# Turning three groups of mixed heads and three columns of the residual by 32x32 block transposes and moved blocks

**Trace summary.** How to read it: one execution, slowest core, us unless ns; L and a number is a source line. 1 busy time by engine, 2 the same in 40 slices (tenths; PEclk the granted TensorE clock), 3 DMA queues, 4 the chain that set the end, 5 groups by cost and what they waited for, 6 DMA issues and landing times.

```text
span 2050.7 us, 23289 instructions
## 1 busy us (share of the span) xinstructions
PE 1994.3 (97%) x8777; PEld 1618.6 (79%) x8777; DVE 1543.5 (75%) x1640; ACT 1083.0 (53%) x1381; POOL 238.8 (12%) x473
## 2 busy tenths in 40 slices
PE   3999999999999999999999999999999999999998
PEld 1777568888788888887788888888888888888887
DVE  7989876767887887867556656656697887978875
ACT  3333535544555655555666755555455655655554
POOL 0000012001103112030100100000003113031130
PEclk9999999999999999999999999999999999999999
DMA  9999998879756657575556555466656667566573
GB/s 400 405 401 376 348 376 296 302 262 316 235 190 208 232 196 232 199 267 165 179 179 199 172 193 174 157 188 211 217 195 215 223 202 231 186 207 233 195 253 116
DMA packets 201498, 488.61 MB, mean 238 GB/s; under 512 B 17680, under 2 KB 24272, under 8 KB 192304
## 3 DMA queue, kind: packets, MB, share of 16 engines
q1 hardware_dynamic: 184784, 461.15, 65.1%
q0 software_dynamic: 15440, 22.57, 3.7%
q10 hardware_dynamic: 1168, 3.46, 0.4%
HBM read 461.94 MB, written 4.19 MB: 227 GB/s over the span
## 4 chain that ended last, share of the span: by engine, by line
PE 85%; DVE 6%; DMA 6%; ACT 2%; issue 1%; ACTq 0%; DVEq 0%
PE ps L614 21%; PE ps L615 20%; PE ps L616 20%; PE ps L644 7%; PE ps L645 7%; PE ps L646 7%; DVE scr L1653 3%; DMA raw<-in_fnet_w 2%; DMA raw<-in_w_mod 2%; DVE w_low L1640 2%; DMA raw<-in_w_mlp_in 1%; DVE scr L1668 1%; ACT w_high L1141 1%; PE ps L796 0%; PE ps L755 0%
## 5 line engine op out<-in xcount | busy, mean ns | idle before, releaser
L1270 ACT ACTIVATE w_high<-raw 128x1024 fp32r<-128x1024 f32 x392 | 414.4, 1060 | 400.7 <-PE ps L616 204.8
L1843 DVE TENSOR_TENSOR w_low<-raw,w_high 128x1024 fp32r<-128x1024 f32 x392 | 477.8, 1221 | 163.3 <-ACT w_high L1270 157.1
L1640 DVE TENSOR_TENSOR w_low<-raw,w_high 128x1024 fp32r<-128x1024 f32 x320 | 386.8, 1221 | 236.3 <-ACT w_high L1141 235.7
L1141 ACT ACTIVATE w_high<-raw 128x1024 fp32r<-128x1024 f32 x320 | 333.3, 1056 | 377.4 <-PE ps L616 260.5
L614 PE MATMUL ps<-w_high,u_high 128*128 128x512 f32 x1152 | 449.9, 391 | 0.7 <-DVE u_low L2250 0.7
L616 PE MATMUL ps<-w_high,u_low 128*128 128x512 f32 x1152 | 448.8, 390 | 0.0
L615 PE MATMUL ps<-w_low,u_high 128*128 128x512 f32 x1152 | 448.8, 390 | 0.0
L614 PE MATMUL ps<-w_high,h_both 128*128 128x512 f32 x896 | 357.8, 399 | 8.0 <-DVE w_low L1640 6.4
L616 PE MATMUL ps<-w_high,h_both 128*128 128x512 f32 x896 | 351.5, 392 | 0.0
L615 PE MATMUL ps<-w_low,h_both 128*128 128x512 f32 x896 | 351.4, 392 | 0.0
L560 POOL DMA_DIRECT2D extra<-scr x384 | 187.7, 497 | 1099.8 <-DVE scr L1957 977.2
(11 more groups left out here) (236 smaller groups left out, 1784.3 us busy)
## 6 DMA issues: line engine op xcount, KB each, us to landing
raw<-in_w_mod SPq DMA_DIRECT2D x96, 1024.0 KB, 7.3
raw<-in_w_mlp_in SPq DMA_DIRECT2D x64, 1024.0 KB, 5.7
raw<-in_w_mlp_out SPq DMA_DIRECT2D x64, 1024.0 KB, 5.2
raw<-in_w_up SPq DMA_DIRECT2D x64, 1024.0 KB, 5.3
raw<-in_w_down SPq DMA_DIRECT2D x64, 1024.0 KB, 5.2
raw<-in_w_in SPq DMA_DIRECT2D x48, 1024.0 KB, 5.1
raw<-in_fnet_w SPq DMA_DIRECT2D x16, 1024.0 KB, 7.0
raw<-in_w_out SPq DMA_DIRECT2D x16, 1024.0 KB, 5.1
```

The costliest lines, as they stand in the source:

```text
L1141: eng.activation(w_high[:, h % LEAD, :], raw[:, slot, (h % 2) * 2 * CW:(h % 2 + 1) * 2 * CW], ACT.Copy).then_inc(high_ready, 1)
L1270: eng.activation(ring(w_high, h % LEAD, 1 if part == 3 else 2), raw_blocks(slot, kind, part), ACT.Copy)\
L1640: eng.tensor_tensor(w_low[:, h % LEAD, :], raw[:, slot, piece], w_high[:, h % LEAD, :].bitcast(f32), ALU.subtract).then_inc(raw_used if h ...
L1843: eng.tensor_tensor(ring(w_low, h % LEAD, count), raw_blocks(slot, kind, part), ring(w_high, h % LEAD, count).bitcast(f32), ALU.subtract). ...
```

**Timings so far.**

- time, median of 3 runs: 2056.41 us (2053.42 to 2060.05)
- profiled execution: time: 2052.5 us
- profiled execution: span: 2050.7 us
- PE (TensorE) busy: 1994.3 us, 97%
- DVE (VectorE) busy: 1543.5 us, 75%
- ACT (ScalarE) busy: 1083.0 us, 53%
- POOL (GpSimd) busy: 238.8 us, 12%
- share of PE in the chain that ended last: 85%
- granted TensorE clock, mean: 0.992

**Computes.**

```python
def rmsnorm(x, g):
    xf = x.astype(jnp.float32)
    var = jnp.mean(xf * xf, axis=-1, keepdims=True)
    return (xf * lax.rsqrt(var + EPS) * g.astype(jnp.float32)).astype(x.dtype)

def head_rmsnorm(o, g):
    of = o.astype(jnp.float32)
    of = of * lax.rsqrt(jnp.mean(of * of, axis=-1, keepdims=True) + EPS)
    b, h, s, d = o.shape
    of = jnp.transpose(of, (0, 2, 1, 3)).reshape(b, s, h * d)
    return (of * g.astype(jnp.float32)).astype(o.dtype)

def second_block(x, g_attn, w_in, b_f, g_out_sb, g_out_fox, w_out, g_mlp, w_up, w_down, g_final):
    o0 = 3 * W_SB
    o1 = o0 + 3 * W_FOX
    for l in range(DEPTH):
        h = rmsnorm(x, g_attn[l])
        proj = jnp.einsum('bsd,de->bse', h, w_in[l])
        qa = split_heads(proj[..., 0:W_SB], N_HEADS_SB)
        ka = split_heads(proj[..., W_SB:2 * W_SB], N_HEADS_SB)
        va = split_heads(proj[..., 2 * W_SB:o0], N_HEADS_SB)
        qf = split_heads(proj[..., o0:o0 + W_FOX], N_HEADS_FOX)
        kf = split_heads(proj[..., o0 + W_FOX:o0 + 2 * W_FOX], N_HEADS_FOX)
        vf = split_heads(proj[..., o0 + 2 * W_FOX:o1], N_HEADS_FOX)
        f_logit = proj[..., o1:].astype(jnp.float32) + b_f[l].astype(jnp.float32)
        log_f = jnp.transpose(jax.nn.log_sigmoid(f_logit), (0, 2, 1))

        o_sb = stick_breaking_attention(qa, ka, va)
        o_fox = forgetting_attention(qf, kf, vf, log_f)
        mixed = jnp.concatenate([head_rmsnorm(o_sb, g_out_sb[l]),
                                 head_rmsnorm(o_fox, g_out_fox[l])], axis=-1)
        x = x + jnp.einsum('bse,ed->bsd', mixed, w_out[l])

        h2 = rmsnorm(x, g_mlp[l])
        u = jax.nn.relu(jnp.einsum('bsd,df->bsf', h2, w_up[l]))
        x = x + jnp.einsum('bsf,fd->bsd', u * u, w_down[l])
    return rmsnorm(x, g_final)
```

**Modification.** Mixed heads of groups 0 to 2: VectorE transposes the 32x32 blocks of `normed` in slot 20 of the next group's loop, GpSimd issues 16 DMAs that move the blocks, and ScalarE and VectorE take the high and low parts from SBUF in slot 2 of the loop after that (behind half 1 of the output projection for group 2). Residual columns 0 to 2: the same, with the block transposes behind halves 14, 19 and 24 of the output projection and the takes behind halves 19, 24 and 29. The last group and the last column are turned on TensorE as before. The diff, with the new functions that it calls:

```diff
--- before.py
+++ after.py
@@ -117,7 +117,7 @@
 
 SLOTS = {5: (("z", 0),), 7: (("z", 1), ("mid", 0)), 10: (("z", 2), ("mid", 1), ("out", 0)),
          13: (("z", 3), ("mid", 2), ("out", 1)), 15: (("mid", 3), ("out", 2)), 18: (("out", 3),),
-         21: (("turn", 0),), 23: (("turn", 1),)}
+         20: (("blocks", 0),)}
 
 LAST_SLOTS = {0: (("z", 0),), 1: (("z", 1),), 2: (("mid", 0),), 3: (("z", 2), ("mid", 1), ("out", 0)),
               5: (("z", 3), ("mid", 2), ("out", 1)), 7: (("mid", 3), ("out", 2)), 8: (("out", 3),),
@@ -126,7 +126,9 @@
 LOW_ROW = 32
 SPLIT_ROWS = LOW_ROW + HEADS
 
-PLAIN_TURNS = {15: 0, 17: 1, 25: 2}
+MIXED_TAKE, LAST_MIXED_TAKE = 2, 1
+X_BLOCKS = {14: 0, 19: 1, 24: 2}
+X_TAKES = {19: 0, 24: 1, 29: 2}
 
 SEVEN, EIGHT, DOWN = range(3)
 PAIRS = HALVES // 2
@@ -321,6 +323,8 @@
         stage = scr[:, 0:TT * CW]
         heads = scr[:, TT * CW:2 * TT * CW].rearrange("p (t n) -> p t n", t=TT)
         normed = scr[:, 2 * TT * CW:3 * TT * CW].rearrange("p (t n) -> p t n", t=TT)
+        mixed_blocks = scr[:, 3 * TT * CW:4 * TT * CW]
+        mixed_exchanged = scr[:, 2 * TT * CW:3 * TT * CW]
         zs = extra[:, 0:768].rearrange("p (b n) -> p b n", b=2)
         ew = extra[:, 768:1536].rearrange("p (b n) -> p b n", b=2)
         gate_rows = extra[0:2 * HEADS, 1024:1024 + 2 * SEQ]
@@ -374,6 +378,8 @@
         hms_ready, hsd_ready, mixed_ready = sem("hms_ready"), sem("hsd_ready"), sem("mixed_ready")
         m_posed, m_high, m_low = sem("m_posed"), sem("m_high"), sem("m_low")
         final_gained = sem("final_gained")
+        m_blocks, m_exchanged = sem("m_blocks"), sem("m_exchanged")
+        x_blocks, x_exchanged = sem("x_blocks"), sem("x_exchanged")
         sums_ready, combined, first_copied = sem("sums_ready"), sem("combined"), sem("first_copied")
         tokens_summed, combos_high, combos_low = sem("tokens_summed"), sem("combos_high"), sem("combos_low")
         xs_kept, xs_back = sem("xs_kept"), sem("xs_back")
@@ -579,6 +585,20 @@
                         eng.dma_start(qk_moved[q * BLOCK:(q + 1) * BLOCK, a * RUN:(a + 1) * RUN],
                                       stage[a * BLOCK:(a + 1) * BLOCK, q * RUN:(q + 1) * RUN])\
                            .then_inc(a_exchanged_pool, 16)
+                if m >= 3 and m % 2:
+                    eng.wait_ge(m_blocks, m // 2)
+                    for a in range(QUADS):
+                        for q in range(QUADS):
+                            eng.dma_start(mixed_exchanged[q * BLOCK:(q + 1) * BLOCK, a * RUN:(a + 1) * RUN],
+                                          mixed_blocks[a * BLOCK:(a + 1) * BLOCK, q * RUN:(q + 1) * RUN])\
+                               .then_inc(m_exchanged, 16)
+            for j in range(NC - 1):
+                eng.wait_ge(x_blocks, j + 1)
+                for a in range(QUADS):
+                    for q in range(QUADS):
+                        eng.dma_start(exchanged[q * BLOCK:(q + 1) * BLOCK, a * RUN:(a + 1) * RUN],
+                                      blocks[a * BLOCK:(a + 1) * BLOCK, q * RUN:(q + 1) * RUN])\
+                           .then_inc(x_exchanged, 16)
             for n in range((QUARTERS - 1) * NC):
                 if n == (QUARTERS - 1) * NC - 2:
                     eng.wait_ge(combined, (4 + 6) * 8)
@@ -1021,8 +1041,6 @@
                 e = ew[:, n % 2, :]
                 if n:
                     eng.wait_ge(mid_taken, n) if g < 2 or n == 2 * GH else eng.wait_ge(probs_ready, n)
-                if g and i == 0:
-                    eng.wait_ge(m_low, TT * g)
                 bank = side(2)
                 if g < 2:
                     eng.wait_ge(mid_in, n + 1)
@@ -1064,7 +1082,8 @@
 
             def attention(g, jobs):
                 for job, i in jobs:
-                    {"z": scores, "mid": middle, "out": weigh_values, "turn": turn_mixed}[job](g, i)
+                    if job != "blocks":
+                        {"z": scores, "mid": middle, "out": weigh_values, "turn": turn_mixed}[job](g, i)
 
             for n in range(3 * GROUPS):
                 if n < 2:
@@ -1103,13 +1122,7 @@
                 if hh == 7:
                     t.add("summed")
                 attention(GROUPS - 1, LAST_SLOTS.get(y, ()))
-                if y in PLAIN_TURNS:
-                    j = PLAIN_TURNS[y]
-                    eng.wait_ge(summed, t.c["summed"] - (y == 15))
-                    if j == 0:
-                        eng.wait_ge(o_taken, GROUPS * GH)
-                        eng.wait_ge(m_low, TT * GROUPS)
-                    plain_turn(TT * j, TT * j + TT)
+            t.add("norm", TT * (NC - 1))
             t.add("stage", TT * NC)
             up_columns(turn_end=True)
             fast_down(0, plain=True)
@@ -1185,7 +1198,7 @@
 
                 j, tt = divmod(i, TT) if at is None else at
                 t.add("norm")
-                eng.wait_ge(n_posed, t.c["norm"])
+                eng.wait_ge(n_posed, t.c["norm"] - t.c["not_posed"])
                 for b in range(4):
                     k = 4 * j + b
                     last = eng.activation(h_high[:, k, tt * P:(tt + 1) * P], side(i % 4)[:, b * P:(b + 1) * P],
@@ -1553,16 +1566,38 @@
                     eng.activation(hsd[:, :], hms[:, :], ACT.Sqrt).then_inc(hsd_ready, 1)
 
             def take_mixed(g, tt):
-                eng.wait_ge(m_posed, 2 * g + tt + 1)
+                eng.wait_ge(m_posed, tt + 1)
                 for b in range(4):
                     k = 4 * g + b
                     last = eng.activation(u_high[:, k, tt * P:(tt + 1) * P], side(2 * tt)[:, b * P:(b + 1) * P],
                                           ACT.Copy, scale=cols[:, V_GO + k:V_GO + k + 1])
                 last.then_inc(m_high, 1)
 
+            def moved_tile(moved, k):
+                return moved.rearrange("p (a k t j) -> p k t a j", k=4, a=QUADS, t=TT)[:, k]
+
+            def scale_moved(dst, moved, gains, j):
+
+                for b in range(4):
+                    k = 4 * j + b
+                    last = eng.activation(dst[:, k, :].rearrange("p (t a j) -> p t a j", t=TT, a=QUADS),
+                                          moved_tile(moved, b), ACT.Copy, scale=gains[:, k:k + 1])
+                return last
+
+            def take_mixed_moved(g):
+                eng.wait_ge(m_exchanged, 2 * SHARE * (g + 1))
+                scale_moved(u_high, mixed_exchanged, cols[:, V_GO:V_GO + KT], g).then_inc(m_high, TT)
+
+            def take_residual_moved(j):
+                eng.wait_ge(x_exchanged, 2 * SHARE * (j + 1))
+                scale_moved(h_high, exchanged, cols[:, V_GM:V_GM + KT], j).then_inc(n_high, TT)
+                t.add("norm", TT)
+                t.add("not_posed", TT)
+
             def attention(g, jobs):
                 for job, i in jobs:
-                    {"z": score_logs, "mid": take_middle, "out": head_root, "turn": take_mixed}[job](g, i)
+                    if job != "blocks":
+                        {"z": score_logs, "mid": take_middle, "out": head_root, "turn": take_mixed}[job](g, i)
 
             for n in range(3 * GROUPS):
                 g, r = divmod(n, 3)
@@ -1587,15 +1622,18 @@
                         forget_gate()
                     if g:
                         attention(g - 1, SLOTS.get(r * HALVES + hh, ()))
+                    if g >= 2 and r * HALVES + hh == MIXED_TAKE:
+                        take_mixed_moved(g - 2)
             for y, (c, j) in enumerate([o for o in OUT_ORDER for _ in range(2)]):
                 high_part()
                 if j == 3 and y % 2:
                     t.add("summed")
                     step_squares(xs, c, t.c["summed"])
                 attention(GROUPS - 1, LAST_SLOTS.get(y, ()))
-                if y in PLAIN_TURNS:
-                    for tt in range(TT):
-                        gain_turned(TT * PLAIN_TURNS[y] + tt, cols[:, V_GM:V_GM + KT])
+                if y == LAST_MIXED_TAKE:
+                    take_mixed_moved(GROUPS - 2)
+                if y in X_TAKES:
+                    take_residual_moved(X_TAKES[y])
             t.add("done", 8 * NC)
             for tt in range(TT):
                 gain_turned(TT * (NC - 1) + tt, cols[:, V_GM:V_GM + KT])
@@ -2230,8 +2268,6 @@
                 own, squares = heads[:, :, i * HD:(i + 1) * HD], normed[:, :, i * HD:(i + 1) * HD]
                 sums = hms[:, :].rearrange("p (t h) -> p t h", t=TT)[:, :, i]
                 eng.wait_ge(o_taken, n + 1)
-                if g and i == 0:
-                    eng.wait_ge(m_posed, 2 * g)
                 link(eng.tensor_tensor(squares, own, own, ALU.mult))
                 link(eng.tensor_reduce(sums, squares, AX.X, ALU.add))
                 if i == GH - 1:
@@ -2253,6 +2289,40 @@
                                                     op0=ALU.mult, op1=ALU.subtract)
                 last.then_inc(m_low, 1)
 
+            def blocks_of(dst, src):
+                dst = dst.rearrange("p (q k t j) -> p t k q j", q=QUADS, k=4, t=TT)
```

(46 more changed lines are left out.)

**After the run.** Change in run time: +0.55%.

The kernel with the change takes 2068.74 us (median of 4 runs, 2066.34 to 2069.43), the kernel before beside it 2056.28 us (4 runs, 2053.42 to 2060.05). The ratio is 1.0055, with a 95% interval of 1.0039 to 1.0072: it is slower, by 12.5 us. The profiled execution of after has a span of 2067.6 us, that of before 2050.7 us.

The account below looks back on a forecast made before the run. TensorE was taken to set the pace where the change acts. Removed turns give 2.6 and 3.0 us, 5.6 us together, less 0.6 us for group 2's take: 5.0 us (0.24%), so 2051.4 us, range 2046.5 to 2056.0.

Parts of the forecast that it names:

- Six turns leave TensorE and give 5.6 us: Attention and output projection on TensorE: three residual turns removed give 2.6 us, three mixed-head turns 3.0 us, together 5.6 us.
- An exchange of 8 us and its landing fits into five or six halves: Moved blocks: DMA issues on GpSimd take 8 us per exchange; with landing they fit the slots' halves, about 2.7 us each.
- Slots are independent: Unstated assumption about successive exchanges; the prediction only fitted one exchange of 8 us and its landing into five or six halves.
- The take of group 2 costs some 0.6 us: Behind half 1 of the output projection: some 2 us on ScalarE between the last group's exponentials, 0.6 us taken off the gain.
- The strongest way to the other side: late blocks, 2 us at each of six takes, 2063 us: At six takes ScalarE stands for late blocks and high parts come late, some 2 us each beyond the gain; slower 0.07.

**Why the prediction was wrong.**

The forecast was 2051.4 us, slightly faster, with a range up to 2056.0 us. The kernel takes 2068.74 us, 12.5 us more than before. The main cause is that the moved blocks of the residual land too late for their takes (a take is the step in which ScalarE and VectorE make the high and low parts from the moved blocks; an exchange is the block transposes, the 16 issues and the landings before it). ScalarE and VectorE work through their lists in order, so both stand at the take (15.4 us on ScalarE over the three takes of the residual) and the weights behind it come late. TensorE then waited 5.1 us for a low part of the weights and 4.4 us for the add of the last output column. Between the adds of the first and the last output column 62.5 us pass, before it was 51.7 us. With the same kernel without the moving DMAs it was 49.5 us, and 2053.03 us in all. With only the residual moved it was 60.2 us, and 2063.87 us in all; with the same DMAs but a second pair of buffers and later takes, 49.0 us, and 2053.81 us in all.

- *Six turns leave TensorE and give 5.6 us.* Right. The attention with the three turns of mixed heads became 2.9 us shorter (3.0 forecast), and the output projection's stretch 2.7 us shorter (2.6 forecast) in the run with the residual moved alone, a second pair of buffers and later takes, where nobody waited for blocks. No run had both gains without a loss.
- *An exchange of 8 us and its landing fits into five or six halves.* This is the step that failed, for the residual, on both sides of the comparison. The issues were sized rightly (7.8 us), but the landing was never given a number. In this stretch the median from issue to landing was 5.1 us, and with 1.3 us of block transposes the first exchange took 14.0 us. And five halves, 13.6 us, are not what an exchange gets: without the moving DMAs, where nobody waited, 12.3, 9.8 and 9.7 us lay between a column's block transposes and its take. The mixed heads' exchanges took about 14 us too, but had 15.1 us and more. The trace of before already had both figures for the landing, from the moves of q and k, issued half by SyncE and half by GpSimd (first line), and those of the hidden activations (second):

```profile
DMA to landing us min/median/max: 1.7/1.8/3.7
DMA to landing us min/median/max: 2.3/3.8/5.6
```

The Trainium skill, "DMA: Bandwidth & Descriptors", section "Anatomy of one DMA — SWDGE (gpsimd) path", fits 2.0 us plus bytes over 436e3 to a DMA that GpSimd issues, an estimate of 2.1 us for 32 KB. The trace comes near it only for the moves of q and k that GpSimd issues (median 1.7 us); for the residual's moves the measured 5.1 us decide.

- *Slots are independent.* The forecast took this without saying it. One pair of buffers, and takes that stand ahead of the next block transposes in VectorE's step, make a round: take, 3.9 us to the next block transposes, some 14 us of exchange, next take. With only the residual moved the rounds took 18.0 and 18.4 us, in the changed kernel 20.6 (with a gap of 2.6 us on GpSimd) and 17.9 us, and the slots give 13.6 us for one. So each round runs late by itself: a wait of 1.6 us at the first take was followed by 8.5 and 5.3 us at the next two. That either the buffers or the slots alone would have cured it is not shown, as the run without waits changed both.
- *The take of group 2 costs some 0.6 us.* Mis-sized: the piece around it grew by 3.2 us. The place was right: the take's 1.7 us on ScalarE stand in front of the copy of the first head's probabilities, and TensorE's wait for them grew from 0.8 to 2.4 us. Behind that wait some eight matmuls started 0.43 instead of 0.23 us apart, which is the other half. With only the mixed heads moved and this take one half later, that longer wait was gone and one of 2.7 us for the low parts stood in its place; the kernel was no faster for it, 2057.69 us against 2055.06 us with the take where the forecast had it.
- *The strongest way to the other side: late blocks, 2 us at each of six takes, 2063 us.* The mechanism is the one that came. It came at the residual's three takes only, with 1.6 to 8.5 us each on ScalarE; of the three takes of mixed heads none waited for a landing in the trace, and with the mixed heads alone moved the kernel took 2055.06 us, within 0.1% of before. That 2063 us lies nearer to the measured time than the forecast does is in part luck, as neither the number of late takes nor their price was right. All ways to a slower kernel together had a chance of 0.07. That was far too low, since the condition was a sum of rows (issues plus landing against halves) that was not carried out.

The parts add up. Between the same pieces of work in both traces, 2.9 us were won on mixed heads, 3.2 us lost at the take of group 2 and 10.8 us lost in the residual's stretch, 11.1 us in all beside the 12.5 us between the medians. The rest, about 1.4 us, lies within what untouched stretches differ by between runs (up to 4.4 us ahead of the attention).

Why the moves of the residual landed later than those of q and k was not isolated by a run. The traces show what went with it. SyncE, which issues the loads of raw weights of 1 MB each, also issues half of the moves of q and k, and its next load comes behind them:

```profile
1071.50 4.95 SPq L494 DMA_DIRECT2D qk_moved<-scr  x8
1076.50 14.54 SPq L399 DMA_DIRECT2D raw<-in_w_in  x4
```

So 46 of the 48 moves of q and k that GpSimd issued in before had no such load in flight, and they landed after 1.7 to 2.1 us. All 147 moves of hidden activations that it issued between 1500 and 1900 us had one in flight, and took 2.3 to 5.6 us. In the residual's third exchange of the changed kernel the two moves issued ahead of a load landed after 1.7 us, the 14 behind it after 5.0 to 5.9 us.

**What to carry to other kernels.**

Before work leaves a busy engine for a path through a DMA, add up the whole path (transposes, every issue, the longest landing in the trace at that place, not the median elsewhere) and compare it with the slots in the same unit. With in-order engines a wait is paid by everything behind it. With one pair of buffers and the take ahead of the next start, the path is a round, from take to take, and the whole round has to fit between two slots, here 17.9 us or more against 13.6. A gain of 0.3% is worth this only if each take has slack: with seven or eight instead of five halves and a second pair of buffers the residual's exchanges gave their 2.7 us in the trace.

**What the runs showed of the hardware.**

A wait of a few us costs more than itself when TensorE's clock falls with it. The windows of after (us, then busy time of PE, PEld, DVE, ACT and POOL, granted clock, DMA share, GB/s):

```profile
1350.00:1355.00 5.00, 5.00 (x23) 4.14 (x23) 0.00 (x0) 0.74 (x2) 0.00 (x0) 1.00 0.27 69
1355.00:1360.00 5.00, 0.43 (x2) 0.01 (x1) 4.00 (x11) 4.75 (x7) 0.31 (x1) 0.86 0.00 0
1360.00:1365.00 5.00, 4.44 (x11) 3.51 (x12) 3.92 (x4) 0.00 (x0) 5.00 (x11) 0.50 0.68 180
1365.00:1370.00 5.00, 5.00 (x22) 4.11 (x21) 1.23 (x1) 1.06 (x1) 2.50 (x6) 0.95 1.06 321
```

Behind 5.1 us of standing still the granted clock is 0.50, the lower level of 1.2 GHz, and matmuls of 512 columns start 0.43 us apart instead of 0.23, for about 5 us. That is 2 us more on top of the wait. The Trainium skill, "TensorE: Matmul & The Clock Gate", section "What's actually happening", names these two levels, 1.2 and 2.4 GHz, and says that activity releases the throttle; the trace agrees, with 0.50 behind the wait and 0.95 in the window from 1365 us, in which the matmuls come 0.23 us apart again. The same pace of 0.43 us came behind waits of 2.4 us (for the probabilities, with only the mixed heads moved) and 2.7 us (for the low parts, with their take one half later). It did not come behind one of 2.45 us with only the residual moved, where the granted clock stayed at 1.00:

```profile
1356.13 0.50 PE L627 MATMUL ps<-w_high,u_high 128*128 128x512 f32 x1 [2.45 <-DVE w_low L1669]
1356.47 0.40 PE L628 MATMUL ps<-w_low,u_high 128*128 128x512 f32 x1
```

So the wait's length alone did not decide it.

And eight 128x128 transposes, each listed with 0.27 us, cost TensorE 0.9 us together. The stretch from the first to the last output column took 51.7 us with the three turns of the residual on TensorE and 49.0 us with them moved and in time. The 2.7 us between bear out the reading from start to start, not the sum of durations, which would have been 6.6 us for the same 24 transposes.
